# A gather ring with two places fewer in an expert-lookup stage

### Which function is being tuned?

```python
def peer_ffn(xn, w_pq, sub_keys, u_tab, v_tab):
    def block(xb):                                   # 128 tokens
        q = (xb @ w_pq).reshape(TOKEN_BLOCK, PEER_HEADS, 2, PEER_QDIM // 2)
        s = jnp.einsum('nhpd,hpkd->nhpk', q, sub_keys)
        ...
        best_s, best_j = lax.top_k(cand, PEER_TOPK)
        expert = jnp.take_along_axis(cand_idx, best_j, axis=-1)
        g = jax.nn.softmax(best_s, axis=-1)
        u = u_tab[expert]
        vv = v_tab[expert]
        act = jax.nn.gelu(jnp.einsum('nd,nhkd->nhk', xb, u), approximate=False)
        return jnp.einsum('nhk,nhkd->nd', g * act, vv)
```

### What was edited?

The list of places that the ring starts with holds eight and no longer ten. Places 8 and 9 are then never used. The ring has 8 places until lookup 120, 7 until 224, 10 until 352 and 13 after (before: 10, 9, 12, 15). Lookups 8 and 9, which waited for `yo_done`, now wait for lookups 0 and 1 to be added. Nothing else is edited, and the areas of the two places stay empty.

```diff
         def ring_table():
 
-            free = list(range(10))
+            free = list(range(R_EARLY))
             place, before, lap, last = [], [], [], {}
             for n in range(NL):
                 if n == HALF_FROM:
                     free = [R_X, 10, 11] + free
                 if n == END_FROM:
                     free = [12, 13, 14] + free
```

### What did one profiled run look like?

One profiled execution on the slowest core, in us unless ns is written; L12 is line 12 of the kernel. 1 busy time (PEld: TensorE's weight loads), 2 busy tenths in 40 slices (PEclk: granted clock), 3 DMA queues, 4 the chain that ended last, 5 costly groups with the idle time before them and its releaser, 6 DMA issues.

```text
span 2152.7 us, 18201 instructions
## 1 busy us (share of the span) xinstructions
PE 1789.9 (83%) x5914; PEld 996.9 (46%) x5914; DVE 1335.2 (62%) x3128; ACT 571.0 (27%) x1315; POOL 785.3 (36%) x595
## 2 busy tenths in 40 slices
PE   3979999899789699999998976888877876776766
PEld 2433455666678666555555632444433322222222
DVE  5077312254842566666677688777766777777765
ACT  1111133365611322222222233222222222222221
POOL 0133633144000134333333354544433544444441
PEclk8979899899999899999999998999998999999999
DMA  8113213102032789999999999999999999999996
GB/s 354 69 54 139 95 79 122 44 30 88 30 130 108 299 327 419 419 419 419 419 417 385 420 418 406 395 419 420 420 419 421 420 420 420 420 419 420 419 420 252
DMA packets 87871, 657.38 MB, mean 305 GB/s; under 512 B 9680, under 2 KB 9696, under 8 KB 14432
## 3 DMA queue, kind: packets, MB, share of 16 engines
q0 software_dynamic: 73728, 536.90, 60.5%
q1 hardware_dynamic: 13888, 119.05, 13.9%
q10 hardware_dynamic: 160, 0.26, 0.1%
HBM read 653.81 MB, written 2.10 MB: 305 GB/s over the span
## 4 chain that ended last, share of the span: by engine, by line
PE 45%; DMA 37%; DVE 6%; ACT 6%; issue 5%; POOL 1%; DVEq 0%; SPq 0%; POOLq 0%; ACTq 0%
DMA sb<-uv_table,sb 36%; PE ps L1000 15%; PE ps L574 6%; PE ps L576 4%; PE ps L895 3%; PE ps L684 2%; PE ps L698 2%; PE ps L923 2%; PE ps L861 1%; PE ps L928 1%; PE ps L634 1%; DVE sb L1737 1%; POOL sb L1902 1%; PE ps L556 1%; PE ps L521 1%
## 5 line engine op out<-in xcount | busy, mean ns | idle before, releaser
L1000 PE MATMUL ps<-sb 128*128 128x512 f32 x1792 | 873.0, 635 | 239.7 <-ACT sb L1299 235.9
L1902 POOL DMA_INDIRECT sb<-uv_table,sb x512 | 596.0, 1164 | 977.8 <-PE ps L1000 725.1
L1737 DVE CUSTOM_DVE_ANT_0 sb<-sb 128x1024 f32<-128x1024 f32 x512 | 627.2, 1225 | 386.5 <-DMA sb<-uv_table,sb 376.6
L1000 PEld LDWEIGHTS ps<-sb 128*128 128x128 f32 x1792 | 346.8, 201 | 728.8 <-issue 384.9
L1299 ACT ACTIVATE sb<-sb 128x128 f32<-128x128 f32 x448 | 158.9, 395 | 621.6 <-DVE sb L1746 613.1
L1288 ACT ACTIVATE sb<-sb 128x2 f32<-128x2 f32 x256 | 51.6, 202 | 405.6 <-DVE sb L1737 405.6
L574 PE MATMUL ps<-sb 128*128 128x512 f32 x304 | 140.1, 615 | 0.0
L1846 POOL TENSOR_SCALAR sb<-sb 128x4096 f32<-128x4096 f32 x6 | 63.7, 10612 | 191.4 <-DMA sb<-w_mod 191.4
L895 PE MATMUL ps<-sb 128*128 128x256 f32 (+1 forms) x608 | 121.1, 355 | 5.0 <-DMA sb<-w_pq 5.0
L895 PEld LDWEIGHTS ps<-sb 128*128 128x128 f32 x608 | 105.1, 199 | 30.9 <-issue 15.4
L684 PE MATMUL ps<-sb 128*128 128x256 f32 x384 | 93.9, 399 | 9.2 <-ACT sb L1128 7.0
(11 more groups left out here) (250 smaller groups left out, 1867.1 us busy)
## 6 DMA issues: line engine op xcount, KB each, us to landing
sb<-w_mod SPq DMA_DIRECT2D x12, 2048.0 KB, 8.6
sb<-w_pq SPq DMA_DIRECT2D x19, 1152.0 KB
sb<-w_merge SPq DMA_DIRECT2D x24, 768.0 KB
sb<-w_proj SPq DMA_DIRECT2D x8, 2048.0 KB, 11.9
sb<-w_merge SPq DMA_DIRECT2D x6, 2304.0 KB, 8.6
sb<-uv_table,sb POOLq DMA_INDIRECT x512, 27.9
sb<-w_merge SPq DMA_DIRECT2D x3, 1536.0 KB, 6.4
sb<-w_out SPq DMA_DIRECT2D x4, 1024.0 KB, 8.8
```

The costliest lines, as they stand in the source:

```text
L1000: mm = pe.matmul(bank(2 * (t % 2) + f), dgw[m % NDG], row_v(n)[:, T * f:T * (f + 1)], start=(i == 0), stop=(i == PH * PK - 2))
L1737: dve.tensor_tensor_reduce(out=row_u(n), in0=row_u(n), in1=n2_tm(u // PH), scale=1.0, scalar=0.0, op0=ALU.mult, op1=ALU.add, accum_out=dot ...
L1902: pool.indirect_dma_start(out=ring[PLACE[n]], out_offset=None, in_=uv_table, in_offset=bass.IndirectOffsetOnAxis(ap=experts[u % 4][:, i:i ...
```

### What were the times without the change?

| | before |
|---|---|
| median of 3 runs | 2152.14 us (2146.82 to 2152.96) |
| profiled execution | 2154.46 us, span 2152.7 us |
| TensorE matmul busy | 1789.9 us (83%) |
| VectorE busy | 1335.2 us (62%) |
| gather queue q0 | 73728 packets, 536.90 MB, 60.5% of 16 engines' span |
| weight queue q1 | 119.05 MB, 13.9% |
| gathers | 512, issued from 720.2 to 2113.1 us |
| GpSimd before a gather, waiting for L1000 | 725.1 us in 370 waits |

### What happened to the run time?

Slower: a run takes 1.6% more time than it did.

The changed kernel took 2186.35 us median against 2152.19 us: 34 us more, a ratio of 1.0163 with a 95% interval of 1.0144 to 1.0181. (One of its four executions was disturbed and took 2634.55 us; the ratio leaves it out, and the other three took 2184.09 to 2187.81 us.) The profiled execution has a span of 2183.1 us, 30.4 us above the one before. The forecast was 2172 us, with a range of 2160 to 2192.

A forecast was written before the change was run, and what follows sets the result against it. The DMA engines were taken to set the lookup stage's pace. Three dry places at 5 us each (15 us), 2 us near 1240 us and 3 us for new gaps sum to 20 us more: 2172 us, range 2160 to 2192.

The forecast's parts named there:

- The verdict and what sets the pace: Lookup stage: DMA engines set the pace, so fewer places in flight cost time; slower by over 0.3%, chance 0.90.
- The start: Before the first row is released: the already dry queue empties 5 us earlier, costing 5 us.
- Eight places in the steady first stage, ten and thirteen at the end: Lookups where the queue never drains, and those after 224: the smaller ring is free or nearly so.
- The middle: From the first tile's end to around 1340 us: dry spells, 1240 us and new gaps, 15 us together.
- the two dry spells: After the first tile's end and around 1340 us: the queue empties 5 us earlier at each, costing 5 us each.
- near 1240 us: Only 8.40 us of transfer was left there; 5 us less leaves 3.4, so an estimated 2 us is added.
- new gaps: Stage with seven places: TensorE releases rows in bursts of four, opening new short gaps, 3 us.
- 10 us of reserve: At ten places a gather was still 15.01 us away when the chain waited; about 10 us would be left.
- Absorbed by TensorE, 2152 us: After each dry spell TensorE is the true limit and later gathers are absorbed: about 2152 us; within 0.3%, chance 0.08.

### Why was the prediction right, and which of its terms were not?

**The verdict and what sets the pace: right.** The forecast was slower, 2172 us (2160 to 2192), because the transfers pace the lookup stage and fewer places only let them idle more often. The kernel took 2186.35 us against 2152.19 (ratio 1.0163, 1.0144 to 1.0181). That transfers and not TensorE set the pace of the kernel before is shown by leaving out 50.4 us of TensorE's merge and output matmuls, from lookup 120 on, with the ring of before: 2148.86 us, 0.998 to 1.0004 of before. The added time is transfer time lost: adding up, over the windows of 4 us from 700 us on that moved less than 420 GB/s, what they moved less, 41.6 us were lost before (to 2100 us) and 72.6 after (to 2152 us), 31.0 more, and the profiled span grew by 30.4 (with the same bytes to move, the two have to agree).

**The main cause.** It is the stage with seven places, lookups 120 to 224, because landed rows are held longer there than seven places allow. A place's turn is its hold, from a row's dot to the next gather into its place, and at least 5.6 us, the shortest time seen from a gather's issue to its dot. Seven places keep the transfers going only if a turn is under seven transfers, 7 x 2.5 = 17.5 us. Between lookups 128 and 164 the median hold was 15.6 us, a turn of 21.2 us or more. With seven places in that stage alone and all others as before, the kernel took 31 us more than before (1.0112 to 1.0173). Seven places for as many lookups later, where the hold is 9.1 us, cost 3.1 us in that stage in the trace, and 8.5 us in the timed median (2 to 11). The medians explain only a part: lookups 128 to 164 lost 16.5 us, and the other 11.2 us were lost in lookups 164 to 224, where the median hold of 9.7 us makes a turn of 15.3 us, under 17.5. Long holds come there in short stretches (a median of 13.6 us in lookups 200 to 207); how they add up to 11.2 us is not shown.

**The start: right.** The forecast gave 5 us to the two gathers that are no longer in flight before the first place is released. With eight places until lookup 120 and nine after, the kernel took 5.7 us more (interval 0.2 to 7.7 us), and the trace has 6.1 us before lookup 8 and none, in sum, between 8 and 224.

**Eight places in the steady first stage, ten and thirteen at the end: right.** Both were forecast as nearly free. Lookups 8 to 128 took 0.4 us less than before, lookups 224 to 511 1.0 us more.

**The middle: the mis-sized term.** The forecast gave 15 us to it: 5 us each at the two dry spells, stretches with the DMA engines partly idle, that the kernel before already had there (the first tile's end, and near 1340 us), 2 us near 1240 us, 3 us for new gaps. It measured 27.7 us in the trace (24.0 with seven places in that stage alone), and that the sum came out within the range owes something to the range's width. The step that failed is the reading of what was left in the queue: a DMA piece of 15.01 us in the chain of waits, less 5 us, was taken for 10 us of reserve, and one of 8.40 us for 3.4. The first was also read as a sample of ten places, where the queue never drains; it is lookup 134, with nine places, in the very stage that lost. But a gather also takes time from issue to dot when next to nothing stands ahead of it: 5.56 us in the chain of the kernel after, where the DMA engines were nearly idle (a share of 0.16 to 0.18) for the first two of these, and no gather of either kernel reached its dot in less than 5.6. So the reserve was 15.01 - 5.6 = 9.4 us and 8.40 - 5.6 = 2.8 us, before 5 us was taken away, and the second was less than those 5. With nine places the shortest time from issue to dot in lookups 128 to 152 was 6.6 us, 1 us above the floor of 5.6. Hence the stage was at its edge with nine places; one place less there cost 12.5 us (1.0036 to 1.0079), and two cost 31. There were not two holes and a little, but a string of dry spells from 1144 to 1260 us (DMA shares down to 0.39), and more near 1368 (0.36).

The Trainium skill's page "DMA: Bandwidth & Descriptors", section "Anatomy of one DMA — SWDGE (gpsimd) path", gives a DMA issued from GpSimd a fixed part of about 2.0 us beside its bytes at 436 GB/s. An estimate from that page for 1.05 MB is 2.0 + 2.4 = 4.4 us. The traces here agree roughly: the 5.56 us in the chain include the issue instruction itself, 1.05 us for this gather, and 4.51 us are left. By that estimate the pieces of 15.01 and 8.40 us held 10.6 and 4.0 us of queue, and the second is less than the 5 us that the change takes.

**What lengthens the holds: several things, no single one.** With 50.4 us of TensorE's merge and output matmuls left out, the smaller ring cost 16.9 us in lookups 128 to 224 instead of 27.7, and 22.6 us in all instead of 34; the part with the output pieces (144 to 176) fell from 11.5 to 4.4. So the length of TensorE's other work is one cause. With VectorE's merge moved two lookups up, which frees TensorE's merge from waiting for a slot's last gather, that stage's cost was 21.3 us, and the whole ring cost 27.6 us instead of 34. The wait itself was gone and lookups 128 to 144 lost 5.7 us instead of 8.8; how much of the 6 us is chance is open, as the intervals of the two ratios overlap. The tile's end, where VectorE's closing steps take 3.7 us and ScalarE loads two tables, remained in both and was not varied. TensorE's clock was not varied either: over lookups 144 to 176 it was granted 0.93 of full speed after, a mean of its two levels (1.2 and 2.4 GHz), and 1.00 before, and the same 120 matmuls that add rows took 58.15 us instead of 53.00. The forecast had put 3 us on new gaps from TensorE's releasing rows in bursts of four, which was too little: in lookups 128 to 144 the rows also waited for VectorE, behind the very gathers that the ring had no place for.

**Absorbed by TensorE, 2152 us: did not happen.** The forecast's way to no change was that TensorE, busy after each dry spell, sets the pace anyway. The lateness that built up by lookup 224 stayed: in the profiled executions 29.4 us at lookup 224, 30.4 at the last.

**Still open:** how the 16.9 us that remain without those matmuls divide between the tile's end, the second half's normalization, the order of waits and TensorE's clock. The matmuls and the order were not changed together.

### What carries over to other kernels?

A first estimate of the places that a ring needs is (hold + lone transit) / transfer time, where the hold runs from a row's first use to the next load into its place and the lone transit is the time from issue to use with nothing queued ahead. It is taken in the stage where rows are held longest: here (16.2 + 5.6) / 2.5 = 8.7 in lookups 128 to 152, and in a quiet stage (9.1 + 5.6) / 2.5 = 5.9. It can come out too low: a median hold hides single long ones, and 11.2 us were lost in lookups where it asks for 6.1 places and the ring had seven. When a chain of waits shows a DMA piece, subtract what a transfer alone takes before calling the rest a queue. And where the consumer of a row waits for something that stands behind later rows in another engine's order, a shorter ring can feed back on itself. Moving that one step up changed nothing with the longer ring (2150.6 us, 0.9987 to 1.0017 of before); with the shorter one the cost fell from 34.2 to 27.6 us, a gain whose size is not clear of the noise.

### What was not expected of the hardware?

The DMA busy share hides nearly half of the lost time. From 700 us to the last gathers, the engines' idle share in windows of 4 us added up to 28.8 us before and 46.1 after, 17.3 more, while the bytes tell of 31.0 more and the span of 30.4. Around a dry spell the engines count as busy and move less: in the kernel after, from 1164 to 1168 us, the share is 0.45 at 113 GB/s, from 1152 to 1156 us 0.95 at 363, and in the whole 50 us that they fall in:

```profile
1150.00:1200.00 50.00, 42.06 (x126) 23.78 (x125) 28.67 (x69) 8.85 (x24) 18.09 (x17) 0.96 0.87 341
```

A share of 0.87 would be 365 GB/s of 420; 341 were moved. Here, for lost transfer time, the column of GB/s is the one to read.
